# Feed-forward gate and up products: weights stationary for all but 512 columns, activations come out turned

## Chip, cores and metric

The kernel runs on one core of one Trainium2 chip. The metric is the device time of one execution in microseconds; the median of three runs stands for a kernel.

## Reference

A stack of four mixers (retention with sparse attention, a gated recurrence, differential attention, chunked attention) on 256 tokens of 1024 features. Behind each mixer stands a feed-forward layer with 2816 hidden columns, and these four layers are what the change touches. In fp32:

```python
# layers 0 and 1
h = x * rsqrt(mean(x * x, -1) + 1e-6) * g
x = x + (silu(h @ w1) * (h @ w3)) @ w2
# layers 2 and 3: no norm ahead, a layer norm behind
gate, up = split(x @ w_in, 2)
x = layer_norm(ALPHA * x + (silu(gate) * up) @ w_out)
```

## The kernel before, in words

**Split products.** Every fp32 operand is held as a high part that the multiplier takes exactly and a low part that is the remainder, both in the 32-bit type that TensorE multiplies in one pass (fp32r). A product is the sum of three: high x high, low x high, high x low. For weights SyncE loads a chunk of 128 x 1024 values into one of four buffers `raw`, ScalarE writes the high part `whi` (`split`, L1966, into one of six buffers), and GpSimd writes the low part `wlo` (`lo`, L2240). A load waits until the low part of the chunk four before is written; a split waits until the last product with the chunk six before is done. The activations lie turned (features on partitions) as `xh` and `xl`, `[128, 8, 256]` each: eight tiles of 128 features, 256 tokens.

**Stages and units.** The work of TensorE is a list of units (`stream_and_units`, L154), eight stages: the mixers are the even ones, the feed-forward layers 1, 3, 5 and 7. In a feed-forward stage the hidden columns come in blocks of `FFB` (L147), five of 512 and one of 256; for each block gate, then up. A block of 512 columns has four chunks of two feature tiles; its units run all chunks for token tile t = 0, then all for t = 1. `product` (L1019) issues one unit:

```python
for j, kt in enumerate(u.kts):
    e.matmul(o, sh[:, kt, xs], whi[h][:, ws], start=..., stop=False)
    e.matmul(o, sl[:, kt, xs], whi[h][:, ws], start=False, stop=False)
e.wait_ge(s_lo, u.chunk + 1)     # t = 0 only; s_hi ahead of the first, likewise
for j, kt in enumerate(u.kts):
    m = e.matmul(o, sh[:, kt, xs], wlo[h][:, ws], start=False, stop=...)
```

So the activations (128 features x 128 tokens) are the stationary operand, loaded anew for each product, the weights move, and the result has tokens on partitions. Gate results lie in the PSUM tile `G[0]`, up results in `G[1]`, one bank per token tile; `A[0]` and `A[1]` are two more tiles of two banks each.

**Around a block.** `gate_silu` (SI, ScalarE, L2024) takes Silu of the gate with 1/rms of each token as the per-partition scale; `gate_times_up` (HM, VectorE, L1458) multiplies by up (and by 1/rms again in stages 1 and 3); `hidden_turn` (HT, TensorE, L1093) turns the result by fp32 transposes against the identity in `CN`, one per 128 columns and token tile, into `A[t]`; `hidden_hi` (HH, ScalarE, L2035) and `hidden_lo` (HL, VectorE, L1470) write the parts `hh` and `hl`, which are the stationary operands of the output product (block `o`, 22 tiles of 128 hidden columns, two halves of 512 output columns). The next block's first unit waits for SI (gate bank) or HM (up bank); the output product's first unit for the last of them. `residual` (RES, L1405) adds the output to `X`.

**The norm.** In stages 1 and 3 `square` (SQ, L1986) sums squares and `norm_rstd` (RS, L1998) makes 1/rms by a sum, Ln (L1954) and Exp (L1956) on ScalarE, with table loads between; SI loads the Silu table again.

**The order.** It is written out by hand in `PLAN`: one text per stage, one line per unit, with the steps that each engine takes behind that unit. Each engine's stream is the steps of its own kinds in this order; semaphores do the rest. Splits, low parts and loads follow the unit that frees their buffer (`split_after`, L213).

Of the kernel before, what the change touches and what calls it, by code (L numbers as in the profile page):

```python
# [16 lines left out]
D = 1024  # L17
# [22 lines left out]
def blocks_of(width):  # L40
    return [min(512, width - c) for c in range(0, width, 512)]

# [19 lines left out]
    "u0": (D, blocks_of(FF)), "u1": (D, blocks_of(FF)), "u2": (D, blocks_of(FF)), "u3": (D, blocks_of(FF)),  # L62
    "g0": (D, blocks_of(FF)), "g1": (D, blocks_of(FF)), "g2": (D, blocks_of(FF)), "g3": (D, blocks_of(FF)),
# [83 lines left out]
FFB = blocks_of(FF)  # L147
# [7 lines left out]
def stream_and_units():  # L155
# [17 lines left out]
    for st in range(8):  # L173
# [147 lines left out]
11: -RS 0  # L321
12: SI 0 0
14: HM 0 0
15: HT 0 0; HM 0 1; HH 0 0
16: HL 0 0; HT 0 1
17: HH 0 1; HL 0 1
20: SI 1 0
23: SI 1 1
28: HM 1 0; HT 1 0
29: HH 1 0  # L330
30: HL 1 0
32: HM 1 1; HT 1 1
33: HH 1 1; HL 1 1
36: SI 2 0
39: SI 2 1
44: HM 2 0; HT 2 0
45: HH 2 0
46: HL 2 0
48: HM 2 1; HT 2 1
49: HH 2 1; HL 2 1  # L340
52: SI 3 0
55: SI 3 1
60: HM 3 0; HT 3 0
61: HH 3 0
# [12 lines left out]
85: TBL
86: HM 5 0; HT 5 0
87: HH 5 0
88: HL 5 0; HM 5 1; HT 5 1  # L360
89: HH 5 1; HL 5 1
104: B1
105: B2
106: RES 0 0; SQ 0 0; B3; XT 0 0
107: XH 0 0
108: XL 0 0
110: RES 0 1; SQ 0 1; XT 0 1
111: XH 0 1
112: XL 0 1
128: RES 1 0; SQ 1 0; XT 1 0  # L370
129: XH 1 0
130: XL 1 0; RS 0
131: SQ 1 1
# [70 lines left out]
10: -SQ 1 0; -RS 0  # L444
14: SI 0 0
15: HM 0 1
16: HM 0 0; HT 0 0; HT 0 1; HH 0 0
17: HH 0 1; HL 0 0; HL 0 1
20: SI 1 0
23: SI 1 1  # L450
28: HM 1 0; HT 1 0
29: HH 1 0
30: HL 1 0
32: HM 1 1; HT 1 1
33: HH 1 1; HL 1 1
36: SI 2 0
39: SI 2 1
44: HM 2 0; HT 2 0
45: HH 2 0
46: HL 2 0  # L460
48: HM 2 1; HT 2 1
49: HH 2 1; HL 2 1
52: SI 3 0
55: SI 3 1
60: HM 3 0; HT 3 0
61: HH 3 0
62: HL 3 0
# [12 lines left out]
86: HM 5 0; HT 5 0  # L480
87: HH 5 0
88: HL 5 0; HM 5 1; HT 5 1
89: HH 5 1; HL 5 1
106: RES 0 0; SQ 0 0
109: SQ 0 1
110: RES 0 1
128: RES 1 0; SQ 1 0; RS 0
130: AP 0 0; AP 1 0; XT 0 0; XH 0 0
131: XL 0 0; XT 1 0; RES 1 1; XH 1 0; SQ 1 1; RS 1
# [68 lines left out]
16: HM 0 1; HT 0 1  # L558
17: HH 0 1; HL 0 1
20: SI 1 0  # L560
23: SI 1 1
28: HM 1 0; HT 1 0
29: HH 1 0
30: HL 1 0
32: HM 1 1; HT 1 1
33: HH 1 1; HL 1 1
36: SI 2 0
39: SI 2 1
44: HM 2 0; HT 2 0
45: HH 2 0  # L570
46: HL 2 0
48: HM 2 1; HT 2 1
49: HH 2 1; HL 2 1
52: SI 3 0
55: SI 3 1
60: HM 3 0; LB 0; HT 3 0
61: HH 3 0
62: HL 3 0
64: HM 3 1; HT 3 1
65: HH 3 1; HL 3 1  # L580
68: SI 4 0
71: SI 4 1
76: HM 4 0; HT 4 0
77: HH 4 0
78: HL 4 0
80: HM 4 1; HT 4 1
81: HH 4 1; HL 4 1
82: SI 5 0
83: SI 5 1
85: TBL  # L590
86: HM 5 0; HT 5 0; TBM 0
87: HH 5 0
88: HL 5 0; HM 5 1; HT 5 1
89: HH 5 1; HL 5 1
90: LB 1
106: RES 0 0; BN 0 0
110: RES 0 1; BN 0 1
121: TBM 1
128: RES 1 0; BN 1 0
129: AG 0; RS 0  # L600
130: AP 0 0
131: AP 1 0; XT 0 0; XH 0 0; XT 1 0; XL 0 0; RES 1 1
# [59 lines left out]
16: HM 0 1; HT 0 1  # L662
17: HH 0 1; HL 0 1
20: SI 1 0
23: SI 1 1
28: HM 1 0; HT 1 0
29: HH 1 0
30: HL 1 0
32: HM 1 1; HT 1 1
33: HH 1 1; HL 1 1  # L670
36: SI 2 0
39: SI 2 1
44: HM 2 0; HT 2 0
# [24 lines left out]
89: HH 5 1; HL 5 1
106: RES 0 0; BN 0 0
110: RES 0 1; BN 0 1  # L700
128: RES 1 0; BN 1 0
129: AG 0; RS 0
130: AP 0 0
131: AP 1 0; RES 1 1; BN 1 1; AG 1; RS 1; AP 0 1; AP 1 1
# [5 lines left out]
class Tally:  # L710
# [33 lines left out]
def program(nc, a, out):  # L744
    ctx = ExitStack()
    with ctx:
# [14 lines left out]
        xh = sb("xh", [128, 8, 256], R)  # L761
        xl = sb("xl", [128, 8, 256], R)
# [54 lines left out]
        sa = [sb(f"sa{i}", [128, 2, 512], F, ffn) for i in range(2)]  # L817
# [192 lines left out]
        def _(e):  # L1010
# [8 lines left out]
            def product(i):  # L1019
                u = UNITS[i]  # L1020
                wide = u.blk[0] == "o" if isinstance(u.blk, tuple) else False
# [9 lines left out]
                if wide and u.st % 2 and u.bank == 0:  # L1031
                    for kt in u.kts:
                        if kt % 4 == 0:
                            e.wait_ge(S["HL"], nth("HL", u.st, kt // 4, u.t))
# [6 lines left out]
                if u.first:  # L1041
# [21 lines left out]
                for j, kt in enumerate(u.kts):  # L1063
# [3 lines left out]
                    if final:  # L1067
                        m.then_inc(s_unit, 1)

# [23 lines left out]
            def hidden_turn(key):  # L1093
                st, b, t = key
                e.wait_ge(S["HM"], nth("HM", *key))
                if b >= 2:
                    e.wait_ge(S["HL"], nth("HL", st, b - 2, t))
                for i in range(FFB[b] // 128):
                    m = e.transpose(A[t][:, 512 * (b % 2) + 128 * i:512 * (b % 2) + 128 * i + 128],  # L1099
                                    sa[b % 2][:, t, 128 * i:128 * i + 128], ident)  # L1100
# [277 lines left out]
            steps = {"XT": x_turn, "HT": hidden_turn, "MT": mixed_turn, "QT": q_turn, "TT": keys_turn,  # L1378
# [15 lines left out]
        def _(e):  # L1394
# [63 lines left out]
            def gate_times_up(key):  # L1458
                st, b, t = key
                n = FFB[b]  # L1460
# [480 lines left out]
        def _(e):  # L1941
# [371 lines left out]
```

## Time and profile before

| | us |
|---|---|
| median of three runs | 1298.74 (1298.72 to 1298.81) |
| the profiled execution, its span from first to last instruction | 1297.4 |
| TensorE busy with products, in that span | 1283.9 |
| VectorE / ScalarE / GpSimd busy | 398.9 / 724.4 / 1026.7 |

The profiled execution's own time is given as its span only. How to read it: a product's duration in the rows is from its start to its modelled end and overlaps the next one, so sums of durations say more than the engine could do; the distance between starts tells the pace. PE is TensorE, PEld its weight loads, DVE VectorE, ACT ScalarE, POOL GpSimd. A line of the timeline is: start in us, duration in us, engine, line of the kernel, operation, output <- inputs, shapes, count (neighbours of one kind are merged), and in brackets the idle time ahead of it with what ended it.

### The profile page before, as it was taken

How to read it: one execution, taken by the hardware profiler on the slowest of the kernel's cores; microseconds unless marked ns; L12 is line 12 of the kernel's file. 1: busy time of each engine (PE TensorE's matmuls, PEld its weight loads, DVE VectorE, ACT ScalarE, POOL GpSimd, SP SyncE). 2: the span in 40 equal slices, each digit the busy share in tenths (PEclk: the TensorE clock that was granted, in tenths of full speed). 3: DMA queues.
4: the chain of work that ended last, by engine and by line, in shares of the span. 5: the costliest groups of instructions: out<-in, count | busy, mean ns of one | idle time of the engine just before them, and what ended most of it. 6: DMA issues, size and time to landing. Idle time of an engine off the chain costs nothing.

```text
span 1297.4 us, 19281 instructions
## 1 busy us (share of the span) xinstructions
PE 1283.9 (99%) x7398; PEld 1058.8 (82%) x7398; DVE 398.9 (31%) x830; ACT 724.4 (56%) x1271; POOL 1026.7 (79%) x874
## 2 busy tenths in 40 slices
PE   9999999999999999999999999999999999999997
PEld 7877888888888878888887787888887888888886
DVE  3565411121166752101005655010103254311102
ACT  6756564454688867554435675444434565544531
POOL 6666788888977548888888777888889977888884
PEclk9999999999999999999999999999999999999999
DMA  8543476665644425656666444666665744666652
GB/s 283 156 127 116 135 237 188 179 182 190 180 149 144 131 75 183 189 179 189 187 191 199 144 147 150 207 191 197 196 195 171 224 150 139 195 202 188 194 176 84
DMA packets 63115, 224.90 MB, mean 173 GB/s; under 512 B 7344, under 2 KB 7984, under 8 KB 63024
## 3 DMA queue, kind: packets, MB, share of 16 engines
q1 hardware_dynamic: 62736, 223.57, 56.6%
q8 instruction: 59, 0.97, 0.3%
q14 instruction: 32, 0.26, 0.1%
q10 hardware_dynamic: 288, 0.10, 0.0%
HBM read 222.59 MB, written 1.05 MB: 172 GB/s over the span
## 4 chain that ended last, share of the span: by engine, by line
PE 94%; POOL 3%; DMA 1%; ACT 1%; DVE 1%; issue 0%; ACTq 0%; DVEq 0%
PE G L1059 27%; PE G L1066 27%; PE G L1060 27%; POOL wlo L2246 3%; PE A L1099 1%; PE A L1173 1%; PE A L1209 1%; PE A L1087 1%; PE A L1233 1%; PE A L1351 0%; PE A L1331 0%; PE A L1312 0%; PE A L1358 0%; DMA raw<-in_w_a 0%; DMA CP<-in_cols 0%
## 5 line engine op out<-in xcount | busy, mean ns | idle before, releaser
L2246 POOL TENSOR_TENSOR wlo<-raw,whi 128x256 fp32r<-128x256 f32 (+2 forms) x866 | 1017.2, 1213 | 253.0 <-ACT whi L1971 252.6
L1971 ACT ACTIVATE whi<-raw 128x1024 fp32r<-128x1024 f32 x403 | 423.3, 1058 | 316.0 <-PE G L1066 298.2
L1059 PE MATMUL G<-whi,xh 128*128 128x512 f32 (+2 forms) x1200 | 459.3, 386 | 4.0 <-DVE xl L1426 2.6
L1060 PE MATMUL G<-whi,xl 128*128 128x512 f32 (+2 forms) x1200 | 448.4, 377 | 0.0
L1066 PE MATMUL G<-wlo,xh 128*128 128x512 f32 (+2 forms) x1200 | 349.8, 377 | 0.2 <-POOL wlo L2246 0.2
L1059 PEld LDWEIGHTS G<-whi,xh 128*128 128x128 f32 x1200 | 225.9, 188 | 47.9 <-issue 6.9
L1060 PEld LDWEIGHTS G<-whi,xl 128*128 128x128 f32 x1200 | 226.1, 188 | 37.6
L1066 PEld LDWEIGHTS G<-wlo,xh 128*128 128x128 f32 x1200 | 218.1, 188 | 43.6 <-POOL wlo L2246 0.6
L1059 PE MATMUL G<-whi,hh 128*128 128x512 f32 x352 | 137.8, 391 | 0.0
L1060 PE MATMUL G<-whi,hl 128*128 128x512 f32 x352 | 137.1, 390 | 0.0
L1066 PE MATMUL G<-wlo,hh 128*128 128x512 f32 x352 | 108.4, 389 | 0.0
L1066 PEld LDWEIGHTS G<-wlo,hh 128*128 128x128 f32 x352 | 66.1, 188 | 13.9
L1060 PEld LDWEIGHTS G<-whi,hl 128*128 128x128 f32 x352 | 66.1, 188 | 13.4
L1059 PEld LDWEIGHTS G<-whi,hh 128*128 128x128 f32 x352 | 66.1, 188 | 13.3
L1465 DVE SCALAR_TENSOR_TENSOR sa<-G,SM,sa 128x512 f32<-128x512 f32 (+1 forms) x24 | 16.8, 705 | 170.4 <-PE G L1066 156.7
L1468 DVE TENSOR_TENSOR sa<-G,sa 128x512 f32<-128x512 f32 (+1 forms) x24 | 15.5, 647 | 163.3 <-PE G L1066 163.3
L1476 DVE TENSOR_TENSOR hl<-A,hh 128x512 fp32r<-128x512 f32 (+1 forms) x48 | 31.0, 647 | 90.6 <-ACT hh L2040 90.6
L1059 PE MATMUL G<-whi,mh 128*128 128x512 f32 x128 | 51.9, 406 | 0.0
L1060 PE MATMUL G<-whi,ml 128*128 128x512 f32 x128 | 50.0, 391 | 0.0
L1409 DVE SCALAR_TENSOR_TENSOR G<-X,G 128x512 f32<-128x512 f32 x16 | 11.1, 692 | 109.6 <-PE G L1066 109.6
L1409 DVE SCALAR_TENSOR_TENSOR X<-X,G 128x512 f32<-128x512 f32 x16 | 10.9, 687 | 106.2 <-PE G L1066 106.1
L1066 PE MATMUL G<-wlo,mh 128*128 128x512 f32 x128 | 39.6, 390 | 0.0
(352 smaller groups left out, 1162.8 us busy)
## 6 DMA issues: line engine op xcount, KB each, us to landing
raw<-in_g SPq DMA_DIRECT2D x88, 512.0 KB, 4.0
raw<-in_u SPq DMA_DIRECT2D x88, 512.0 KB, 4.0
raw<-in_d SPq DMA_DIRECT2D x88, 512.0 KB, 4.1
raw<-in_w_h SPq DMA_DIRECT2D x32, 512.0 KB, 3.6
raw<-in_w_e SPq DMA_DIRECT2D x24, 512.0 KB, 3.7
raw<-in_w_a SPq DMA_DIRECT2D x24, 512.0 KB, 3.7
raw<-in_w_b SPq DMA_DIRECT2D x24, 512.0 KB, 3.6
raw<-in_w_eo SPq DMA_DIRECT2D x8, 512.0 KB, 3.5
```

The source lines that it names most:

```text
L1059: e.matmul(o, sh[:, kt, xs], whi[h][:, ws], start=u.first and j == 0, stop=False)
L1060: e.matmul(o, sl[:, kt, xs], whi[h][:, ws], start=False, stop=False)
L1066: m = e.matmul(o, sh[:, kt, xs], wlo[h][:, ws], start=False, stop=u.stop and final)
L1087: m = e.transpose(A[t][:, 512 * b + 128 * i:512 * b + 128 * i + 128], X[:, t, 512 * b + 128 * i:512 * b + 128 * i + 128], ident)
L1099: m = e.transpose(A[t][:, 512 * (b % 2) + 128 * i:512 * (b % 2) + 128 * i + 128], sa[b % 2][:, t, 128 * i:128 * i + 128], ident)
L1173: m = e.matmul(tile[:, at:at + nk], qs[i], ks[i], start=not mask, stop=True, skip_group_check=True)
L1409: e.scalar_tensor_tensor(out=x if st < 4 else ps, in0=x, scalar=1.0 if st < 4 else ALPHA, in1=ps, op0=ALU.mult, op1=ALU.add).then_inc(S["R ...
L1465: e.scalar_tensor_tensor(out=s_, in0=ps, scalar=rstd[st - 1, t], in1=s_, op0=ALU.mult, op1=ALU.mult).then_inc(S["HM"], 1)
L1468: e.tensor_tensor(s_, ps, s_, ALU.mult).then_inc(S["HM"], 1)
L1476: e.tensor_tensor(hl[sl], ps, hh[sl].bitcast(F), ALU.subtract).then_inc(S["HL"], 1)
L1971: e.activation(whi[c % NH][:, 0:n], raw[c % NR][:, 0:n], ACT.Copy).then_inc(s_hi, 1)
L2246: m = e.tensor_tensor(wlo[c % NH][:, i:j], raw[c % NR][:, i:j], whi[c % NH][:, i:j].bitcast(F), ALU.subtract)
```

## The change

Block 0 (512 columns) stays as it was. The other 2304 hidden columns come in 18 slices of 128 (`FFB`, `TURNED`), one chunk of 128 x 1024 per slice and matrix: eight feature tiles of 128 columns. For these the slice of weights is the stationary operand and the tokens move: `xh` and `xl` become halves of one tensor `xx` (`[128, 8, 512]`), and a slice is one unit of eight products of 512 columns (high weights with both parts) and eight of 256 (low weights with the high part). The result has hidden columns on partitions, 256 columns of main part and 256 of the remainder side by side in one bank; four banks for gate and four for up take turns. For each slice ScalarE copies the remainder out (GX, UX), VectorE adds it (GA, HU), ScalarE takes Silu (SG), VectorE multiplies (HU), ScalarE and VectorE write the parts (HB, HW) of `hh` and `hl` directly. In stages 1 and 3, 1/rms of a token is now needed along the free axis: VectorE scales the identity by it (DR), TensorE multiplies by ones (RM), ScalarE copies the row (RV), and GA multiplies it in. The up branch's 1/rms moves to the output: `residual` takes it as its scalar.

```diff
+FFB = [512] + [128] * ((FF - 512) // 128)
+TURNED = range(1, len(FFB))
...
                 for j, name in enumerate((f"g{i}", f"u{i}")):
                     parts, at[j] = feed(name, D, width, at[j])
-                    block(st, (name[0], blk), parts, width, j, D)
+                    if blk in TURNED:
+                        (c, kts), = parts
+                        units.append(Unit(st, (name[0], blk), c, 0, kts, width, j, True, True))
+                    else:
+                        block(st, (name[0], blk), parts, width, j, D)
...
 10: -SQ 1 0
-11: -RS 0
+11: -RS 0; DR 0; DR 1
 12: SI 0 0
+13: RM; RV
 14: HM 0 0
 15: HT 0 0; HM 0 1; HH 0 0
-16: HL 0 0; HT 0 1
-17: HH 0 1; HL 0 1
-20: SI 1 0
...
+16: HL 0 0; HT 0 1; GX 1; GA 1
+17: HH 0 1; HL 0 1; SG 1; UX 1; HU 1
+18: HB 1; HW 1; GX 2; GA 2
+19: SG 2; UX 2; HU 2
...
+50: HB 17; HW 17; GX 18; GA 18
+51: SG 18; UX 18; HU 18
+52: HB 18; HW 18; TBL
...
-10: -SQ 1 0; -RS 0
+10: -SQ 1 0; -RS 0; DR 0; DR 1
+12: RM; RV
 14: SI 0 0
...
-        xh = sb("xh", [128, 8, 256], R)
-        xl = sb("xl", [128, 8, 256], R)
+        xx = sb("xx", [128, 8, 512], R)
+        xh, xl = xx[:, :, 0:256], xx[:, :, 256:512]
...
+        def turned_bank(key, part):
+            _, blk = key
+            tiles, at = ((A, 512), (G, 0), (G, 512), (A, 0))[(blk - 1) % 4]
+            return tiles[part][:, at:at + 512]
...
+                    elif u.st % 2 and wide:
+                        last = max(b for b in TURNED if (b - 1) % 4 == 1 + u.t)
+                        e.wait_ge(S["HW" if u.bank else "SG"], nth("HW" if u.bank else "SG", u.st, last))
...
+            def turned_product(u):
+                st, (kind, blk) = u.st, u.blk
+                part = 0 if kind == "g" else 1
+                h, o = u.chunk % NH, turned_bank((st, blk), part)
+                e.wait_ge(s_hi, u.chunk + 1)
+                if blk > 4:
+                    e.wait_ge(S["HW" if part else "SG"], nth("HW" if part else "SG", st, blk - 4))
+                elif blk == 4:
+                    e.wait_ge(S["HL"], nth("HL", st, 0, part))
+                elif blk > 1:
+                    e.wait_ge(S["HM" if part else "SI"], nth("HM" if part else "SI", st, 0, blk - 2))
+                elif part == 0 and st < 4:
+                    e.wait_ge(S["RV"], nth("RV", st))
+                for kt in u.kts:
+                    e.matmul(o[:, :], whi[h][:, 128 * kt:128 * kt + 128], xx[:, kt, :], start=kt == 0, stop=False)
+                e.wait_ge(s_lo, u.chunk + 1)
+                for kt in u.kts:
+                    m = e.matmul(o[:, 0:256], wlo[h][:, 128 * kt:128 * kt + 128], xx[:, kt, 0:256], start=False,
+                                 stop=kt == u.kts[-1])
+                m.then_inc(s_unit, 1)
+
+            def rstd_rows(key):
+                e.wait_ge(S["DR"], max(nth("DR", key[0], t) for t in range(2)))
+                e.matmul(A[0][:, 512:768], ones[:, :], spread[:, :], start=True, stop=True).then_inc(S["RM"], 1)
...
+                if st in (1, 3):
+                    e.wait_ge(S["RS"], nth("RS", st - 1, t))
+                    e.scalar_tensor_tensor(out=x, in0=ps, scalar=rstd[st - 1, t], in1=x, op0=ALU.mult,
+                                           op1=ALU.add).then_inc(S["RES"], 1)
+                    return
...
+            def spread_rstd(key):
+                st, t = key
+                e.wait_ge(s_unit, BEGIN[st])
+                e.wait_ge(S["RS"], nth("RS", st - 1, t))
+                if nth("DR", *key) == min(nth("DR", st, i) for i in range(2)):
+                    e.memset(ones[:, :], 1.0)
+                e.tensor_scalar(spread[:, 128 * t:128 * t + 128], ident, rstd[st - 1, t], None, ALU.mult
+                                ).then_inc(S["DR"], 1)
+
+            def gate_sum(key):
+                st, blk = key
+                o = turned_bank(key, 0)[:, 0:256]
+                e.wait_ge(S["GX"], nth("GX", *key))
+                if st > 4:
+                    e.tensor_tensor(o, o, sg[:, blk % 4, :], ALU.add).then_inc(S["GA"], 1)
+                    return
+                e.tensor_tensor(o, o, sg[:, blk % 4, :], ALU.add).then_inc(s_dve, dv.up())
+                e.wait_ge(S["RV"], nth("RV", st))
+                own()
+                e.tensor_tensor(o, o, rows[:, :], ALU.mult).then_inc(S["GA"], 1)
...
+            def rstd_copy(key):
+                e.wait_ge(S["RM"], nth("RM", *key))
+                e.activation(rows[:, :], A[0][:, 512:768], ACT.Copy).then_inc(S["RV"], 1)
+
+            def gate_rest(key):
+                st, blk = key
+                if blk > 4:
+                    e.wait_ge(S["HU"], nth("HU", st, blk - 4))
+                e.wait_ge(s_unit, ENDS[st, ("g", blk), 0])
+                e.activation(sg[:, blk % 4, :], turned_bank(key, 0)[:, 256:512], ACT.Copy).then_inc(S["GX"], 1)
```

## Rows read from the trace of the kernel before

**Rows 1.** The page's busy times (us, share, instructions) by engine, and TensorE's granted clock in tenths.

```profile
PE 1283.9 (99%) x7398; PEld 1058.8 (82%) x7398; DVE 398.9 (31%) x830; ACT 724.4 (56%) x1271; POOL 1026.7 (79%) x874
...
PEclk9999999999999999999999999999999999999999
```

**Rows 2.** The page's chain that ended last, shares of the span by engine.

```profile
PE 94%; POOL 3%; DMA 1%; ACT 1%; DVE 1%; issue 0%; ACTq 0%; DVEq 0%
```

**Rows 3.** Timeline of TensorE, stage 1, second block: first and thirty-seventh of its products.

```profile
182.35 0.39 PE L1059 MATMUL G<-whi,xh 128*128 128x512 f32 x1
...
190.51 0.39 PE L1059 MATMUL G<-whi,xh 128*128 128x512 f32 x1
```

**Rows 4.** Timeline of all engines, stage 1: the 256-wide block and its end.

```profile
272.24 0.28 PE L1059 MATMUL G<-whi,xh 128*128 128x256 f32 x1
272.24 0.19 PEld L1060 LDWEIGHTS G<-whi,xl 128*128 128x128 f32 x1
...
273.68 0.28 PE L1059 MATMUL G<-whi,xh 128*128 128x256 f32 x1
...
276.29 0.64 PE L1066 MATMUL G<-wlo,xh 128*128 128x256 f32 x4
...
276.77 0.40 PE L1059 MATMUL G<-whi,hh 128*128 128x512 f32 x1
```

**Rows 5.** Timeline of TensorE around one group of four transposes of the hidden activations.

```profile
191.87 0.60 PE L1099 MATMUL A<-CN,sa 128*128 128x128 f32 x4
192.23 0.48 PE L1059 MATMUL G<-whi,xh 128*128 128x512 f32 x1
192.54 0.40 PE L1060 MATMUL G<-whi,xl 128*128 128x512 f32 x1
...
193.70 0.40 PE L1059 MATMUL G<-whi,xh 128*128 128x512 f32 x1
```

**Rows 6.** Timeline of TensorE, retention scores: fp32 products of 256 columns.

```profile
125.64 0.60 PE L1268 MATMUL A<-W 128*128 128x256 f32 x2
126.07 0.38 PE L1269 MATMUL A<-W 128*128 128x128 f32 x2
```

**Rows 7.** Timelines of ScalarE and TensorE, stage 1: the norm's last step, unit 14's start.

```profile
169.40 0.20 ACT L1956 ACTIVATE SM<-SM 128x1 f32<-128x1 f32 x1
...
170.52 0.39 PE L1059 MATMUL G<-whi,xh 128*128 128x512 f32 x1
```

**Rows 8.** Timeline of all engines, stage 3, from unit 13 to the second block.

```profile
517.44 0.39 PE L1059 MATMUL G<-whi,xh 128*128 128x512 f32 x1
517.67 0.20 ACT L1956 ACTIVATE SM<-SM 128x1 f32<-128x1 f32 x1
...
521.37 0.69 ACT L2032 ACTIVATE sa<-G,SM 128x512 f32<-128x512 f32 x1
...
522.21 0.47 PE L1059 MATMUL G<-whi,xh 128*128 128x512 f32 x1 [0.53 <-ACT sa L2032]
```

**Rows 9.** Groups by line and shape: count, busy us, mean ns of one, idle before.

```profile
L1857 DVE MEMSET A<- 128x128 f32 x13 | 2.1, 165 | 0.3
L1588 DVE TENSOR_SCALAR W<-A,SM 128x128 f32<-128x128 f32 x8 | 2.9, 406 | 0.4
L1476 DVE TENSOR_TENSOR hl<-A,hh 128x256 fp32r<-128x256 f32 x8 | 3.4, 425 | 15.5 <-ACT hh L2040 15.5
L2040 ACT ACTIVATE hh<-A 128x256 fp32r<-128x256 f32 x8 | 3.0, 376 | 2.2 <-PE A L1099 2.2
L1971 ACT ACTIVATE whi<-raw 128x1024 fp32r<-128x1024 f32 x400 | 420.8, 1060 | 313.7 <-PE G L1066 298.0 <-DMA raw<-in_g 3.9 <-DMA raw<-in_u 2.8
```

**Rows 10.** Timelines of GpSimd and VectorE, stage 1: low parts, and the recurrence's bound.

```profile
172.62 9.48 POOL L2246 TENSOR_TENSOR wlo<-raw,whi 128x1024 fp32r<-128x1024 f32 x4 [3.14 <-ACT whi L1971]
...
276.46 4.77 POOL L2246 TENSOR_TENSOR wlo<-raw,whi 128x1024 fp32r<-128x1024 f32 x2 [0.86 <-ACT whi L1971]
...
279.34 2.96 DVE L1753 TENSOR_TENSOR HN<-HN 128x1024 f32<-128x1024 f32 x1
```

More of the change, by code:

```diff
@@ L557 @@
 14: HL 0 0
[L558 to L602, printed above, removed]
+16: HM 0 1; HT 0 1; GX 1; GA 1
+17: HH 0 1; HL 0 1; SG 1; UX 1; HU 1
+18: HB 1; HW 1; GX 2; GA 2
+19: SG 2; UX 2; HU 2
+20: HB 2; HW 2; GX 3; GA 3
+21: SG 3; UX 3; HU 3
+22: HB 3; HW 3; GX 4; GA 4
+23: SG 4; UX 4; HU 4
+24: HB 4; HW 4; GX 5; GA 5
+25: SG 5; UX 5; HU 5
+26: HB 5; HW 5; GX 6; GA 6
+27: SG 6; UX 6; HU 6
+28: HB 6; HW 6; GX 7; GA 7
+29: SG 7; UX 7; HU 7
+30: HB 7; HW 7; GX 8; GA 8
+31: SG 8; UX 8; HU 8
+32: HB 8; HW 8; GX 9; GA 9
+33: SG 9; UX 9; HU 9
+34: HB 9; HW 9; GX 10; GA 10
+35: SG 10; UX 10; HU 10
+36: HB 10; HW 10; GX 11; GA 11
+37: SG 11; UX 11; HU 11
+38: HB 11; HW 11; GX 12; GA 12
+39: SG 12; UX 12; HU 12
+40: HB 12; HW 12; LB 0; GX 13; GA 13
+41: SG 13; UX 13; HU 13
+42: HB 13; HW 13; GX 14; GA 14
+43: SG 14; UX 14; HU 14
+44: HB 14; HW 14; GX 15; GA 15
+45: SG 15; UX 15; HU 15
+46: HB 15; HW 15; GX 16; GA 16
+47: SG 16; UX 16; HU 16
+48: HB 16; HW 16; GX 17; GA 17
+49: SG 17; UX 17; HU 17
+50: HB 17; HW 17; TBM 0; GX 18; GA 18
+51: SG 18; UX 18; HU 18
+52: HB 18; HW 18; TBL
+54: LB 1
+70: RES 0 0; BN 0 0
+74: RES 0 1; BN 0 1
+85: TBM 1
+92: RES 1 0; BN 1 0
+93: AG 0; RS 0
+94: AP 0 0
+95: AP 1 0; XT 0 0; XH 0 0; XT 1 0; XL 0 0; RES 1 1
 """,
@@ L816, in program @@
         hl = sb("hl", [128, 22, 256], R, ffn)
-        sa = [sb(f"sa{i}", [128, 2, 512], F, ffn) for i in range(2)]
+        sa = sb("sa", [128, 2, 512], F, ffn)
+        sg = sb("sg", [128, 4, 256], F, ffn)
+        su = sb("su", [128, 4, 256], F, ffn)
+        ones = sb("ones", [128, 128], F, ffn)
+        spread = sb("spread", [128, 256], F, ffn)
+        rows = sb("rows", [128, 256], F, ffn)
         ffn.close()
@@ L1020, in product @@
                 u = UNITS[i]
+                if u.width == 128:
+                    return turned_product(u)
                 wide = u.blk[0] == "o" if isinstance(u.blk, tuple) else False
@@ L1095, in hidden_turn @@
                 e.wait_ge(S["HM"], nth("HM", *key))
[L1096 to L1100, printed above, removed]
+                for i in range(4):
+                    m = e.transpose(A[t][:, 128 * i:128 * i + 128], sa[:, t, 128 * i:128 * i + 128], ident)
                 m.then_inc(S["HT"], 1)
@@ new lines, in hidden_made, with turned_hidden_lo @@
+            def hidden_made(key):
+                st, blk = key
+                o = turned_bank(key, 1)[:, 0:256]
+                e.wait_ge(S["UX"], nth("UX", *key))
+                e.tensor_tensor(o, o, su[:, blk % 4, :], ALU.add).then_inc(s_dve, dv.up())
+                e.wait_ge(S["SG"], nth("SG", *key))
+                own()
+                e.tensor_tensor(o, o, sg[:, blk % 4, :], ALU.mult).then_inc(S["HU"], 1)
+            def turned_hidden_lo(key):
+                st, blk = key
+                e.wait_ge(S["HB"], nth("HB", *key))
+                e.tensor_tensor(hl[:, blk + 3, :], turned_bank(key, 1)[:, 0:256], hh[:, blk + 3, :].bitcast(F),
+                                ALU.subtract).then_inc(S["HW"], 1)
```

324 lines of the change are left out of this document (160 added, 164 removed), and 4 rows, old and new, of the table SIGNALS.

## The prediction

> **What bounds the kernel now.** I read the page first. TensorE is busy 99% of a span of 1297.4 us, at the full clock in all 40 slices [rows 1]. The chain that ended last is 94% TensorE [rows 2]. A moment taken off TensorE's own stream is therefore a moment off the span, and a wait put into it comes on top; work on the other engines counts only where TensorE would wait for it. So the prediction needs the true price of a product, which is not its listed duration (0.39 us, overlapped with the next) but the distance from start to start.
>
> The timeline gives that. From 182.35 to 190.51 us TensorE issues 36 products of 512 columns: 8.16 / 36 = **0.2267 us** each [rows 3]. That stretch holds units with t = 0, whose two waits (for the weights' high part and their low part) are long satisfied, and the rhythm doesn't break at them. In the last, 256-wide block of a stage 12 products take 273.68 - 272.24 = 1.44 us, **0.120 us** each [rows 4]. Halving the columns does not halve the price: each product has a fixed part of 2 x 0.120 - 0.2267 = 0.0133 us. Each has its own weight load, listed at 0.19 us; the load starts together with the product ahead of it and runs under it, and even at 0.120 us spacing nothing is added. Going from width 256 to 512 is free as well: four products from 276.29, the next kind at 276.77, that is 4 x 0.120 [rows 4].
>
> **Term 1, the products.** Take 128 weight columns of one matrix (gate or up), all tokens. Before, in a 512-wide block: 48 products per 512 columns, so 12 x 0.2267 = 2.720 us. After: 8 products of 512 (high weights times both parts) and 8 of 256 (low weights times the high part): 8 x 0.2267 + 8 x 0.120 = 2.773 us. The streamed columns are the same, 6144; four more fixed parts cost 0.053 us. For the last 256 columns the old form took 24 x 0.120 = 2.880 us, so there the new one saves 0.107 us. Over the four feed-forward stages: 4 x 2 x 16 = 128 slices at +0.0533 and 16 at -0.1067: 6.83 - 1.71 = **+5.1 us**. The 128-wide stationary tile and both widths are shapes the trace shows; only which operand is the weight changes, and I take the same spacing.
>
> **Term 2, the transposes removed.** The hidden activations of columns 512 to 2815 come out turned, so hidden_turn stays for block 0 alone. Removed per stage: 8 groups of four and 2 groups of two. One group of four, from the transpose at 191.87 to the unit after next at 193.70, makes a unit last 1.83 instead of 6 x 0.2267 = 1.36 us: 0.47 us, of which 0.36 is the transposes and the rest a slow restart (0.31 from the first product to the second, 192.23 to 192.54) [rows 5]. A group of two I put at half. 4 x (8 x 0.47 + 2 x 0.235) = **-16.9 us**, all on TensorE's stream, nothing hides it now.
>
> **Term 3, the new row of norms.** In stages 1 and 3 the gate now needs 1/rms along the free axis: VectorE spreads it over a diagonal (DR: a memset and two scalings of 128x128), TensorE multiplies by ones (RM), ScalarE copies (RV). RM is one fp32 product of 128x256: two such with nothing between take 126.07 - 125.64, so 0.215 us [rows 6], plus 0.09 of slow restart: 0.3 per stage. Its wait is new, and everything behind it on TensorE's queue (the rest of block 0, then the turned blocks) waits along. In stage 1 the last step of the norm on ScalarE starts at 169.40 and lasts 0.20 us; TensorE reaches RM at 170.52 [rows 7]. In stage 3 the same step ends at 517.87, but RM stands one unit earlier, at 517.44 [rows 8]. DR: a memset of 128x128 is 0.165 us; a scaling of 128x128 from SBUF isn't in the rows, so I bound it by the memset (0.165) and by the one that reads PSUM (0.406) [rows 9], and take 0.25, nearer the memset as both sides are in SBUF. 0.165 + 2 x 0.25 and about 0.2 for two hand-overs (estimated from 521.37 + 0.69, the end of the Silu, to 522.21) make 0.87 (0.7 to 1.2): stage 1 is ready at 170.47, no wait; stage 3 at 518.74, a stall of 1.3 us (1.1 to 1.6). What goes there: TensorE now loses 0.7 us in stage 3 before the second block, for the Silu that frees its bank (start 522.21, due 517.44 + 3 x 1.36 = 521.52) [rows 8]; the new second block writes another bank, so this goes, with its 0.09 restart. What is late next on ScalarE is RV, with a split and the Silu of block 0 behind it; RV is due three units (4.1 us) later and that Silu 9 us later, so nothing follows. Sum: 2 x 0.3 + 1.3 - 0.8 = **+1.1 us** (0.9 to 1.6).
>
> **What I cost at nothing, and its cover.** Per pair of turned slices TensorE works 2 x 2.773 = 5.55 us. ScalarE: two splits of 1.06 and four passes of 128x256 at 0.38 = 3.6 us. VectorE: five passes at 0.425 = 2.1 us. GpSimd: two low parts of 2.37 = 4.7 us [rows 9, 10], as many as before. Banks and copies rotate over four slices, so a chain has three slices (16 us) to end in. The tightest place is the output product: its first bank is freed by the Silu of the last gate slice. From that slice's end: 0.2 hand-over, copy 0.38, add and multiply 0.425 each, Silu 0.38, and small gaps make 2.0 us, 2.2 if a split stands ahead, against 2.77 us of the up slice that covers it; without cover it costs the excess, four times. The loads keep size and number (512 KB), in the queue's same order; each buffer is now held for one slice instead of a whole block, so they start earlier. Residuals take the norm in place of 1.0 in the same instruction.
>
> **Sum:** 5.1 - 16.9 + 1.1 = -10.7 us. The durations come from the profiled execution (1297.4 us of span); the median, 1298.74 us, stands 1.3 above it, which I leave as it is: **1288.0 us**.
>
> **Rivals.**
> - *Weights that can't be loaded ahead.* The weight load is now the instruction behind the waits for both parts. If it stops being pulled ahead there, each of the 2 x 144 half-slices opens with a hiccup. Its price by the nearest row is the slow restart, 0.09 us: 288 x 0.09 = 26 us, 1314 us, slower. It decides from 10.7 / 288 = 0.037 us per half-slice. For it: in the old blocks a wait never guarded a load that reads the awaited data. Against it: the old t = 0 units carry the same waits without a break [rows 3], and the weights are split six buffers ahead. 0.11, of which 0.04 ends within the measurement.
> - *Every load in the open.* The load would follow its product instead of running under it: 4 more loads of 0.19 per slice, 144 x 0.76 = +109, less 15.8 of terms 2 and 3: 1392 us. The rows speak against it plainly: a load runs under the product ahead at either width [rows 4]. The Trainium skill, TensorE: Matmul & The Clock Gate, section "The mechanism", says that a load overlaps a running product only if they use different row groups; by that rule these full-height loads would lie open, and this trace disagrees at both widths. 0.01.
> - *Late seams.* VectorE's spread in stages 1 and 3 is held up, or the output product waits for its Silu. A VectorE pass over SBUF operands alone that began at 279.34 took 2.96 us and ended 1.07 us after GpSimd's pass did (276.46 + 4.77 = 281.23) [rows 10]. The Trainium skill, SBUF - State Buffer, section "Who interferes with whom", says that the two share a port pair that one of them holds for a whole instruction; the row agrees. If each spread meets a GpSimd pass, it loses up to 2.37 us, twice: 1288.0 + 4.7 = 1292.7 us. Against it: GpSimd is idle for 3.14 us ahead of 172.62 [rows 10], and in stage 3 the split that would start it now stands behind RV. 0.12.
>
> **How the numbers follow.** My forecast has 0.76, the three rivals 0.11, 0.01 and 0.12. No change by measurement is 0.2%, 2.6 us. Faster: 0.76 + 0.12 = 0.88; within: 0.04; slower: 0.07 + 0.01 = 0.08. The range reaches down by the bounds of the sum (0.02 on 40 transposes' groups, 0.2 on the seams, and 0.7 should stage 3 show none of its stall) to 1285.5 and up over the late seams to 1294.0; above it lie the first two rivals, 0.12.
>
> **What would show it.** After the change: transposes from sa 32 instead of 176; products of 512 columns in the turned blocks spaced 0.227 and of 256 0.120, without a break where a slice changes; an idle of about 1.3 us ahead of the product by ones in stage 3 and none in stage 1; no wait at the first output product; GpSimd still near 2.37 us a pass. A spacing over 0.13 for the 256-wide products, or a gap of 0.04 at every slice, would prove the sum wrong.

## The result and the profile after

The changed kernel takes **1292.82 us** (median of five, 1291.71 to 1295.53) beside 1298.74 (1298.68 to 1299.27) for the one before: ratio 0.9959, 95% interval 0.9948 to 0.9969. It is faster, by 5.9 us where 10.7 were forecast. Two things stand out before any reading: nearly half of the gain is missing, and the runs of the changed kernel spread over 3.8 us where those of before spread over 0.6.

The profiled execution took 1292.82 us, its span is 1291.0. Its page: busy times with counts, the granted clock, and the chain that ended last.

```profile
PE 1275.3 (99%) x7642; PEld 1065.2 (83%) x7642; DVE 486.0 (38%) x1080; ACT 773.4 (60%) x1481; POOL 1030.8 (80%) x874
...
PEclk9999999999999999999999999999999999999999
...
PE 94%; POOL 2%; ACT 1%; DMA 1%; DVE 1%; issue 0%; SPq 0%; ACTq 0%; DVEq 0%
```

TensorE is still the bound, at the full clock in every slice of the page, and 94% of the chain, as before [rows 1, 2]. VectorE and ScalarE have 87 and 49 us more work than before; but for the spread in stage 3, below, TensorE doesn't wait for it.

**A turned slice.** Timeline of TensorE, stage 1, one slice of 128 weight columns and the start of the next:

```profile
225.00 2.00 PE L1105 MATMUL G<-xx,whi 128*128 128x512 f32 x8
226.84 1.12 PE L1108 MATMUL G<-xx,wlo 128*128 128x256 f32 x8
227.79 0.40 PE L1105 MATMUL G<-xx,whi 128*128 128x512 f32 x1
```

The slice takes 227.79 - 225.00 = 2.79 us, 2.793 as a mean of three neighbours (from 180.31 to 188.69), where 2.773 was forecast. The 256-wide half is as forecast: 0.95 / 8 = 0.119 us. The 512-wide half is not: 1.84 / 8 = **0.230 us** against 0.2267 [rows 3]. No single gap makes this up: the first five distances are 0.228 to 0.236 us, the last three 0.227.

**The seams.** Timeline of TensorE, the product by ones (L1115) and the product behind it, in stage 1 and in stage 3:

```profile
170.62 0.59 PE L1115 MATMUL A<-spread,ones 128*128 128x256 f32 x2
170.86 0.59 PE L1079 MATMUL G<-whi,xx 128*128 128x512 f32 x1
...
516.88 0.70 PE L1115 MATMUL A<-spread,ones 128*128 128x256 f32 x2 [1.21 <-DVE spread L1527]
517.23 0.58 PE L1079 MATMUL G<-whi,xx 128*128 128x512 f32 x1
```

No wait in stage 1, 1.21 us in stage 3 (1.3 forecast); the old wait of 0.53 us for the Silu [rows 8] is gone, and the first output product (275.28) follows the last slice without idle time. Timeline of GpSimd in stage 1, and the group of the transposes that are left:

```profile
223.88 2.40 POOL L2353 TENSOR_TENSOR wlo<-raw,whi 128x1024 fp32r<-128x1024 f32 x1 [0.40 <-ACT whi L2053]
```

```profile
L1144 PE MATMUL A<-CN,sa 128*128 128x128 f32 x32 | 4.6, 272 | 0.0
```

GpSimd's pass takes 2.40 us and it has 0.40 us to spare each time [rows 10]; the transposes are 32 in place of 176.

**By stage**, from the starts of each stage's first product: the gate and up products of stages 1, 3, 5 and 7 took 126.18, 126.92, 127.20 and 126.36 us and take 124.59, 126.02, 125.16 and 124.31: -6.6 us. The output products take 0.27, 0.28, 0.27 and 0.28 us less: -1.1. So the four feed-forward layers gain 7.7 us. And one stage that the change doesn't touch loses: the first products of the third mixer (stage 4, by w_a) took 87.27 us and take **88.74**, +1.5. The rest is -0.1, and the spans differ by 6.4.

**The stall of stage 4.** Timelines of TensorE, ScalarE and SyncE's queue, in this order:

```profile
717.21 0.44 PE L1253 MATMUL A<-CN,W 128*128 128x128 f32 x2 [2.20 <-DVE W L1675]
...
707.19 1.06 ACT L2053 ACTIVATE whi<-raw 128x1024 fp32r<-128x1024 f32 x1 [0.72 <-PE G L1086]
712.52 1.06 ACT L2053 ACTIVATE whi<-raw 128x1024 fp32r<-128x1024 f32 x1 [4.27 <-DMA raw<-in_w_a]
...
713.96 0.33 ACT L2201 ACTIVATE A<-A,SM 128x128 f32<-128x128 f32 x1
...
702.65 1.09 SPq L953 DMA_DIRECT2D LC<-in_lng  x1
703.78 0.43 SPq L954 DMA_DIRECT2D LC<-in_lnb  x1
705.05 11.73 SPq L949 DMA_DIRECT2D raw<-in_w_a  x5
```

Read it from the top. TensorE waits 2.20 us for softmax weights. The Exps that make them (713.96) stand on ScalarE behind a rounding of weights that itself waited 4.27 us for a load. That load was issued at 705.05, behind two row broadcasts for the later layer norm (512 KB each), and landed 7.4 us after its issue. In the kernel before the same load landed in 5.4 us and TensorE waited 0.16. One small thing is odd: the first broadcast's issue took 1.09 us on the queue, where it took 0.43 before. Timelines of TensorE and SyncE's queue, before:

```profile
718.90 0.44 PE L1209 MATMUL A<-CN,W 128*128 128x128 f32 x2 [0.16 <-DVE W L1594]
...
706.34 0.43 SPq L936 DMA_DIRECT2D LC<-in_lng  x1
```

### The profile page after: what moved, and what is told of

Its sections match the earlier page's. It is cut to its first block, busy times and chain, and to the rows that moved or that the text cites. A ratio compares the mean times of both kernels' runs of the same rounds, so it can differ in the third digit from the quotient of the medians.

```text
span 1291.0 us, 20471 instructions
## 1 busy us (share of the span) xinstructions
PE 1275.3 (99%) x7642; PEld 1065.2 (83%) x7642; DVE 486.0 (38%) x1080; ACT 773.4 (60%) x1481; POOL 1030.8 (80%) x874
## 4 chain that ended last, share of the span: by engine, by line
PE 94%; POOL 2%; ACT 1%; DMA 1%; DVE 1%; issue 0%; SPq 0%; ACTq 0%; DVEq 0%
PE G L1079 17%; PE G L1086 17%; PE G L1080 17%; PE G L1105 10%; PE A L1105 10%; PE A L1108 5%; PE G L1108 5%; POOL wlo L2353 2%; PE A L1217 1%; PE A L1253 1%; PE A L1134 1%; DMA raw<-in_w_a 1%; PE A L1277 1%; PE A L1395 0%; PE A L1356 0%; PE A L1375 0%
## 5 line engine op out<-in xcount | busy, mean ns | idle before, releaser
L1079 PE MATMUL G<-whi,xx 128*128 128x512 f32 (+1 forms) x560 | 224.4, 401 | 3.5 <-DVE xx L1475 2.4
L1080 PE MATMUL G<-whi,xx 128*128 128x512 f32 (+1 forms) x560 | 216.8, 388 | 0.0
L1086 PE MATMUL G<-wlo,xx 128*128 128x512 f32 (+1 forms) x560 | 171.3, 388 | 0.2 <-POOL wlo L2353 0.2
L1105 PE MATMUL A<-xx,whi 128*128 128x512 f32 x576 | 144.6, 393 | 0.0
L1105 PE MATMUL G<-xx,whi 128*128 128x512 f32 x576 | 144.2, 392 | 0.0
L1079 PEld LDWEIGHTS G<-whi,xx 128*128 128x128 f32 x560 | 105.3, 188 | 27.8 <-issue 5.7
L1086 PEld LDWEIGHTS G<-wlo,xx 128*128 128x128 f32 x560 | 104.4, 188 | 23.0 <-POOL wlo L2353 0.6
L1080 PEld LDWEIGHTS G<-whi,xx 128*128 128x128 f32 x560 | 105.4, 188 | 18.5
L1105 PEld LDWEIGHTS A<-xx,whi 128*128 128x128 f32 x576 | 103.7, 189 | 18.7
L1105 PEld LDWEIGHTS G<-xx,whi 128*128 128x128 f32 x576 | 103.6, 189 | 18.5
L1108 PE MATMUL G<-xx,wlo 128*128 128x256 f32 x576 | 80.3, 282 | 0.0
L1108 PE MATMUL A<-xx,wlo 128*128 128x256 f32 x576 | 80.3, 282 | 0.0
```

Source lines behind the costliest of these rows:

```text
L1079: e.matmul(o, sh[:, kt, xs], whi[h][:, ws], start=u.first and j == 0, stop=False)
L1105: e.matmul(o[:, :], whi[h][:, 128 * kt:128 * kt + 128], xx[:, kt, :], start=kt == 0, stop=False)
L1108: m = e.matmul(o[:, 0:256], wlo[h][:, 128 * kt:128 * kt + 128], xx[:, kt, 0:256], start=False, stop=kt == u.kts[-1])
```

## The experiments

All times are medians; the kernel before took 1298.8 to 1299.0 us beside each. At that median its spans are 1297.0 to 1297.2 us, 1.8 below; the execution profiled ahead of the prediction (span 1297.4) was so some 0.4 us long, and a difference of spans against it comes out that much larger.

### The transposes alone

```diff
-28: HM 1 0; HT 1 0
+28: HM 1 0
...
```

> The kernel before, without the 144 transposes of the hidden activations of blocks 1 to 5 (left out of the computation; the copies behind them read what the bank holds). By term 2 they cost 16.9 us of TensorE's stream, so 1281.8 us; if the slow restart belongs to something else than the transposes (0.11 of each 0.47), only 12.9 us, 1285.8 us; if other work hides behind them, nothing, 1298.7 us.

Without these 144 transposes, **1281.72 us** (1281.41 to 1282.09; 0.9869, 0.9854 to 0.9883): -17.06 us, stage 4 at 87.08 and a narrow spread. Term 2 (-16.9) holds.

### Low-weight products as wide as the others

```diff
-                    m = e.matmul(o[:, 0:256], wlo[h][:, 128 * kt:128 * kt + 128], xx[:, kt, 0:256], start=False,
+                    m = e.matmul(o[:, :], wlo[h][:, 128 * kt:128 * kt + 128], xx[:, kt, :], start=False,
```

> The changed kernel, with the low weights' products also 512 columns wide (both parts of all tokens), so no product of 256 columns is left in the turned slices. Theory W (a product of 512 columns runs at 0.23 us only after narrower ones, else at 0.227): 16 x 0.2267 = 3.63 us per slice. Theory T (the passes of ScalarE and VectorE over PSUM slow the products) or S (weights as the stationary operand are slower): 16 x 0.23 = 3.68 us or more. Time by W about 1293 + 144 x 0.83 = 1413 us, by T or S 1420 us.

One execution: 1412.83 us. Timeline of TensorE, stage 1:

```profile
183.73 1.98 PE L1108 MATMUL G<-xx,wlo 128*128 128x512 f32 x8
185.55 1.98 PE L1105 MATMUL G<-xx,whi 128*128 128x512 f32 x8
187.36 1.98 PE L1108 MATMUL G<-xx,wlo 128*128 128x512 f32 x8
189.17 0.39 PE L1105 MATMUL G<-xx,whi 128*128 128x512 f32 x1
```

Each half-slice takes 1.81 us, 0.2267 a product. With one width alone the extra is gone, and neither the seam between two half-slices nor the stationary weights cost anything. The 0.230 comes from the change of width.

### Fewer changes of width

The high-weight products of gate and up run back to back, then the low-weight ones of both.

```diff
+                if part == 0 and blk < len(FFB) - 1:
+                    return
+                for v in ((UNITS[UNITS.index(u) - 1],) if part and blk < len(FFB) - 1 else ()) + (u,):
+                    h, o = v.chunk % NH, turned_bank((st, blk), 0 if v.blk[0] == "g" else 1)
...
```

> The changed kernel, with the high products of a gate and an up slice back to back (16 of 512 columns), then the low products of both (16 of 256): about half the changes from 256 to 512 columns (19 instead of 36 per stage). If the slow spacing after a change ends within eight products: 68 x 0.027 = 1.8 us faster than the changed kernel. If it lasts as long as the turned blocks do (theories T and S, or W with a long stretch): no difference. If the later end of the gate slices makes a wait: slower, up to 2 us per stage.

**1291.63 us** (1291.01 to 1293.14; 0.9947, 0.9932 to 0.9961). Timeline of TensorE, stage 1:

```profile
185.59 3.82 PE L1105 MATMUL G<-xx,whi 128*128 128x512 f32 x16
189.25 2.08 PE L1112 MATMUL G<-xx,wlo 128*128 128x256 f32 x16
191.16 0.63 PE L1105 MATMUL A<-xx,whi 128*128 128x512 f32 x2
```

Sixteen wide products take 3.66 us, 0.03 over 16 x 0.2267. So the extra belongs to the first products behind a change of width. With half as many changes each feed-forward stage gained 0.31 us, 1.2 in all (1.8 expected).

### The product by ones two units later in stage 3

```diff
-12: RM; RV
-14: SI 0 0
+14: RM; RV; SI 0 0
```

> The changed kernel, with the product by ones and the copy of its row two units later in stage 3 (behind unit 14). If the idle of 1.2 us ahead of that product in stage 3 is the wait for the spread, it goes: 1.2 us off the span, nothing else moves. If it only moves to the second block (its copy comes late) or to the Silu behind it: no difference.

1292.92 us (1290.83 to 1293.77; 0.9952, 0.9936 to 0.9969). Stage 3's gate and up products fell from 126.02 to 124.54 us, so the stall is as sized, but stage 4 rose to 90.19 and took it back. This moved the question to stage 4.

### The two broadcasts elsewhere

```diff
-                if c == first[4] + 12:
+                if c == first[4] + 20:
                     e.wait_ge(S["AP"], 4)
                     gb_rows(0)
```

> The changed kernel with one edit: the two row broadcasts of the layer norm (gains and shifts, 512 KB each) are issued behind the 21st weight load of stage 4, in place of the 13th. Theory D (the stall of stage 4 comes from these two transfers: they lie between two weight loads, the second of which lands 7.4 us after its issue, ScalarE's next rounding waits 4.27 us for it, the Exps of the scores queue behind it): the products by w_a in stage 4 take 87.2 us as before the change, in place of 88.74, no wait of TensorE for the softmax over 0.3 us is left, the time falls by 1.5 us to about 1291.3, and the spread of the runs narrows from 3.8 us to under 1. Theory Q (the stall follows from the changed kernel itself, whose ScalarE or GpSimd comes late into stage 4, whatever the transfers do): stage 4 stays at 88.7 and the time at 1292.8.

**1290.43 us** (1290.16 to 1290.75; 0.9935, 0.9922 to 0.9949). Stage 4's products take 86.49 us: 2.25 less, 0.6 below the kernel before. The spread is gone with the stall.

The same edit in the kernel before:

> The kernel before the change with the same edit (broadcasts behind the 21st weight load of stage 4). Theory D: there the load behind the broadcasts already lands in time but for a wait of TensorE of 0.16 us, so the time moves by 0.2 us at most, and the products of stage 4 stay at 87.1 to 87.3 us. If it gains over 1 us, then the broadcasts cost both kernels the same and are no part of the change.

1298.88 us (0.9999, 0.9990 to 1.0008), stage 4 at 87.07. And one load earlier there (`first[4] + 11`):

> The kernel before the change with the broadcasts behind the 12th weight load of stage 4, one load (2.8 us) earlier than there. Theory P (how long the broadcasts take hangs on the moment at which they meet the other transfers; the changed kernel only brings them 0.57 us nearer to the start of the stage): here too one of the loads behind them lands some 2 us later than the 5.5 us of before, or TensorE's wait for the softmax grows from 0.16 us towards 2. Theory R (in a kernel with the old products they are never slow): the landing stays at 5.5 us and the time at 1298.7.

1298.88 us (0.9999, 0.9990 to 1.0008), stage 4 at 87.06; the broadcasts landed in 4.5 and 6.1 us, the load behind them in 5.4. Theory P falls as far as the weight loads go: meeting them one load earlier costs nothing. In stage 4 the broadcasts harm only the changed kernel, and in the old one and these two variants of it their issues take 0.43 us each. So what holds the issue up in the changed kernel?

### Three edits together

Pairs, the product by ones two units later, and the broadcasts behind the 21st load.

> The changed kernel with three edits together: the high-weight products of gate and up back to back and then the low-weight ones of both (measured alone 1.2 us), the product by ones of stage 3 two units later (1.5 us in its stage, which stage 4 took back), and the two broadcasts behind the 21st weight load. If the three costs are separate: 1292.8 - 1.2 - 1.5 - 1.5 = 1288.6 us, with stage 3's gate and up products at 124.2 and stage 4's at 87.2 us. If the stall of stage 4 has another source than the broadcasts: 1290 to 1291.6.

**1288.21 us** (1288.00 to 1288.82; 0.9918, 0.9905 to 0.9932), the fastest of the kernels that do the whole computation: stage 3 at 124.51, stage 4 at 86.47. The three costs are separate and add.

### What meets the broadcasts

The answer was in the DMA view. Queues of the changed kernel, first in the 0.4 us from 702.2, then in the 2 us from there, with microseconds from issue to landing:

```profile
q8 instruction: 1, 0.02, 14.5%
...
q8 instruction: 1, 0.02, 2.9%
...
LC<-in_lng SPq DMA_DIRECT2D x1, 512.0 KB, 6.1
LC<-in_lnb SPq DMA_DIRECT2D x1, 512.0 KB, 7.3
```

Queue 8 carries instructions: 61 transfers, 1.00 MB in the span. Whose they are the row doesn't say; TensorE has by far the most, 15,284 listed products and weight loads. One such block holds a DMA engine for 2.9% of 16 x 2 us = 0.93 us, and it starts at 702.45, 0.2 us ahead of the first broadcast's issue. Blocks and broadcasts' issues, start and length of each in us, in ten cases where an issue was slow (blocks from the trace's DMA records, issues from SyncE's timeline; those not named lie in stage 4, and the runs are described above):

| kernel | block starts | takes | issue starts | takes |
|---|---|---|---|---|
| before, stage 6 | 1009.26 | 0.97 | 1009.24 | 1.33 |
| before, broadcasts at 20, stage 6 | 1008.88 | 1.35 | 1008.84 | 1.77 |
| before, broadcasts at 11, stage 6 | 1009.07 | 1.16 | 1009.03 | 1.57 |
| without transposes, stage 6 | 995.71 | 0.95 | 996.01 | 1.02 |
| changed | 702.45 | 0.93 | 702.65 | 1.09 |
| low 512 wide | 762.19 | 0.96 | 762.57 | 0.95 |
| pairs | 701.36 | 0.96 | 701.86 | 0.83 |
| product by ones later | 700.86 | 0.96 | 700.99 | 1.20 |
| broadcasts at 20 | 728.49 | 1.50 | 728.45 | 1.90 |
| three edits | 726.96 | 1.19 | 726.95 | 1.57 |

Whenever the issue began, it ends 0.34 to 0.37 us after the block does; so do the other five issues of broadcasts that took over 0.5 us in these traces. Blocks of 1.16 to 1.50 us go with issues of 1.57 to 1.90. The block that met the broadcasts at 20 shows as 1.50 us in the 2 us from 728.4:

```profile
q8 instruction: 1, 0.02, 4.7%
```

So moving the broadcasts didn't free them of the block. It put them where TensorE doesn't wait for the loads behind them, as in stage 6 of the kernel before. In the kernel before the block came at 713.5, seven microseconds late for the broadcasts of stage 4. If the blocks are TensorE's, then the change, which alters the number of its instructions, moves the place where each falls. To test this without moving a load or a broadcast, TensorE's program was made longer at its very start, where it waits for x anyway:

```diff
-            keep_awake(8)
+            keep_awake(4)
+            for _ in range(18):
+                e.matmul(G[1][0:32, 0:32], PJ0[:, 0, 0:32], PJ0[:, 0, 0:32], start=True, stop=True)
```

> The changed kernel with one edit ahead of all its work: of the eight 128-wide products that TensorE does on a constant tile while it waits for the first rows of x, four go and 18 of 32x32 come, so its program is 14 fp32 products (56 instructions) longer at that point, and each later transfer of its instructions (queue 8, 16 KB, 256 instructions) comes some 28 products, 6.3 us, earlier: 696.1 in place of 702.4 us. The broadcasts and the loads stay where they are. Theory F (the stall of stage 4 comes from such a transfer that starts 0.25 us ahead of the first broadcast's issue): the two issues take 0.43 us each, the load behind them lands in about 5.4 us in place of 7.4, the products by w_a in stage 4 take 86.5 us in place of 88.74 and the time is 1290.4 as with the broadcasts moved. Theory G (it comes from the broadcasts, whatever TensorE's program transfers do): stage 4 stays at 88.7 and the time at 1292.8.

**1290.74 us** (1290.63 to 1290.97; 0.9937, 0.9924 to 0.9949). The block starts at 696.98. Timelines of SyncE's queue and ScalarE, then the landings from the DMA view:

```profile
702.87 0.43 SPq L953 DMA_DIRECT2D LC<-in_lng  x1
703.34 0.43 SPq L954 DMA_DIRECT2D LC<-in_lnb  x1
...
710.47 1.06 ACT L2055 ACTIVATE whi<-raw 128x1024 fp32r<-128x1024 f32 x1 [1.99 <-DMA raw<-in_w_a]
```

```profile
LC<-in_lng SPq DMA_DIRECT2D x1, 512.0 KB, 4.4
LC<-in_lnb SPq DMA_DIRECT2D x1, 512.0 KB, 5.8
```

The same broadcasts at the same place now cost nothing: stage 4 at 86.46 us. And the block moved with TensorE's program, so it is TensorE's. The Trainium skill, Runtime: NRT & Kernel Launch, section "Instruction fetch mechanics", says that instructions come in 16 KiB blocks of 256 by the engine's own DMA queue, and that crossing into a block is mostly hidden. The size agrees with this trace (1.00 MB / 61, and 61 x 256 = 15,616 beside the 15,284); here one block was not hidden, and cost 2.3 us by way of a late load and ScalarE.

The reverse, in the kernel before, with 26 small products (88 instructions more):

> The kernel before the change with the same kind of edit, four 128-wide products replaced by 26 of 32x32: 22 products (88 instructions) more, so that the transfer of TensorE's instructions of 713.5 us comes some 44 products earlier, at about 705.95, 0.4 us ahead of the first broadcast's issue at 706.34. Theory F: the first broadcast's issue is held to about 1.34 us past the start of that transfer (it takes some 0.95 us in place of 0.43), the broadcasts land in 6 and 7.3 us in place of 4.5 and 5.7, the load behind them in about 7 in place of 5.4, TensorE waits for the softmax 1.5 to 2.3 us in place of 0.16, stage 4's products by w_a take 88.5 to 89.3 us in place of 87.1 to 87.3, and the time is 1300.3 to 1301.2: the old kernel gets the stall of the changed one. If the transfer misses the issue by its place, nothing moves. Theory G: 1298.9.

1299.51 us (1.0005, 0.9996 to 1.0013), stage 4 at 87.06: a miss, as the block came at 700.7 instead of 705.95. The place of a block doesn't go by the count of instructions alone there. With 16 small ones:

> Control for the run with 26: the kernel before with four 128-wide products replaced by 16 of 32x32, 12 products more; the transfer then comes at about 709.4 us, 2.5 us behind both broadcasts' issues and between two loads' issues. Theory F: nothing moves, stage 4's products by w_a at 87.1 to 87.3 us, the time 1298.9. If it is slower by over 0.5 us, it is the added products or the transfers anywhere, not the meeting of the two, that cost.

1299.03 us (1.0001, 0.9992 to 1.0010), stage 4 at 87.06, the block at 703.3 (709.4 expected), with no effect. Between these, 10 and 9 small products:

> The kernel before the change with four 128-wide products at its start replaced by 10 of 32x32: 6 products (24 instructions) more. Without any, the transfer of TensorE's instructions next to the broadcasts starts at about 713; with 12 more it was seen at 703.05 and with 22 at 700.5, so 6 more should put it at about 705.7 to 706, inside the 0.9 us ahead of the first broadcast's issue at 706.4. Theory F: that issue is held to 1.34 us past the transfer's start, the broadcasts land in about 6 and 7.3 us in place of 4.5 and 5.7, and the load behind them in about 7 in place of 5.4; TensorE's wait for the softmax goes from nothing to between 0.5 and 2.3 us, and the products by w_a in stage 4 to 87.6 to 89.3 us in place of 87.06. Theory G: 87.06 and 1298.9. If the transfer misses the issue by its place, the run says nothing of either.

> The same with 9 of 32x32: 5 products (20 instructions) more, which puts the transfer some 0.45 us later than with 6, at about 706.2. Theory F as there if it starts ahead of one of the two broadcasts' issues by under 0.9 us (706.4 and 706.85); else nothing moves.

Both show the stall. With 10 the block starts at 706.05: 1303.19 us, ratio 1.0026 (1.0015 to 1.0037), runs from 1300.09 to 1305.10, stage 4 at **89.47** us (87.6 to 89.3 expected). Timelines of SyncE's queue and ScalarE, then the wait of TensorE, then the load's landing from the DMA view:

```profile
706.18 1.20 SPq L936 DMA_DIRECT2D LC<-in_lng  x1
707.42 0.43 SPq L937 DMA_DIRECT2D LC<-in_lnb  x1
...
716.23 1.06 ACT L1973 ACTIVATE whi<-raw 128x1024 fp32r<-128x1024 f32 x1 [4.45 <-DMA raw<-in_w_a]
```

```profile
PE A L1209 <- DVE W L1596: 2.4, 1, 2.4
```

```profile
raw<-in_w_a SPq DMA_DIRECT2D x1, 512.0 KB, 7.6
```

The old kernel has the changed kernel's stall, row by row; the issue again ends 0.37 us after the block. With 9 the block starts at 705.60, the issue takes 0.81 us, TensorE waits 1.8 us, stage 4 takes 90.49: 1302.58 us, ratio 1.0034 (1.0013 to 1.0055), runs from 1299.68 to 1311.88. Stage 4 lost 3.4 us here where the wait accounts for 1.8. Windows of 2 us (busy times of PE, PEld, DVE, ACT, POOL; granted clock; DMA share; GB/s), then TensorE's timeline:

```profile
718.00:720.00 2.00, 0.45 (x6) 0.05 (x2) 1.35 (x5) 0.48 (x4) 1.54 (x3) 1.00 0.71 246
720.00:722.00 2.00, 1.78 (x6) 1.49 (x7) 1.30 (x2) 0.67 (x3) 0.00 (x0) 0.60 0.61 182
722.00:724.00 2.00, 2.00 (x7) 1.57 (x6) 0.54 (x2) 1.26 (x6) 0.00 (x0) 0.55 0.22 88
724.00:726.00 2.00, 2.00 (x11) 1.62 (x10) 1.82 (x5) 0.95 (x1) 0.00 (x0) 1.00 0.00 0
```

```profile
721.01 0.63 PE L1060 MATMUL G<-whi,xl 128*128 128x512 f32 x1
721.44 0.63 PE L1059 MATMUL G<-whi,xh 128*128 128x512 f32 x1
721.86 0.63 PE L1060 MATMUL G<-whi,xl 128*128 128x512 f32 x1
```

Behind the wait the granted clock is at its lower level (1.2 of 2.4 GHz) for most of some 3 us, and products are 0.43 us apart: another 1.6 us. The same shows in the run with the product by ones later (granted clock 0.79, 0.50 and 0.85 from 714 to 720, stage 4 at 90.19), and not in the profiled execution of the changed kernel, whose wait was longer than the 1.8 us here. So the stall costs 2.3 us, or 3.4 to 3.7 where the clock falls behind it. That this is the spread of the changed kernel's runs (1291.7 to 1295.5) is argued, not shown, for the longest of them have no profile. For it: kernels with the stall spread over 2.1 to 12.2 us, those without over 0.2 to 1.3. Against it: one of the 19 executions of the kernel before beside the last two runs took 1303.82 us, where the other 18 lie between 1298.70 and 1299.16, and it has no profile either.

## Why the prediction was right or wrong

**What bounds the kernel** was right, and so were the direction and the means: TensorE's stream is the time, and taking transposes off it pays.

**Term 2**, -16.9 us: -17.06 measured.

**Term 3**, +1.1, had the right steps and came out at +1.6. The product by ones didn't wait in stage 1, the spread of stage 3 was ready 0.88 us behind the norm's last step (0.87 forecast, though the row cited for two hand-overs gives 0.15 for one), and the old wait went with its restart. Two sizes were low. The product by ones costs 0.48 us and not 0.3: block 0 of stage 1 runs from 150.59 to 173.60 before and from 150.69 to 174.18 after. And moving it out of the stall gave 1.48 us back in stage 3, which is the stall (1.3 forecast) and its slow restart. 2 x 0.48 + 1.48 - 0.8 = 1.64.

**Term 1 was mis-sized**, and this is the step that failed: "Going from width 256 to 512 is free as well". It is not: a slice takes 2.793 us and not 2.773. The run without transposes gives the whole term. From the first product behind block 0 to the first output product it takes 99.03 and 99.05 us in stages 5 and 7, the changed kernel 100.98 in both. That is 1.94 us a stage, **+7.8 us** in four where +5.1 was forecast. The trace of before had it: I read one distance behind the 256-wide block, its last product to the first of 512 [rows 4], and stopped. The starts behind that one, at 276.77:

```profile
277.01 0.40 PE L1060 MATMUL G<-whi,hl 128*128 128x512 f32 x1
277.24 0.39 PE L1059 MATMUL G<-whi,hh 128*128 128x512 f32 x1
277.47 0.40 PE L1060 MATMUL G<-whi,hl 128*128 128x512 f32 x1
277.70 0.62 PE L1066 MATMUL G<-wlo,hh 128*128 128x512 f32 x2
```

They are 0.93 / 4 = 0.233 us apart. With 2.7 us from term 1, 0.5 from term 3 and -0.2 from term 2, the -10.7 forecast become the -7.7 measured in the feed-forward layers.

**What the sum left out**: stage 4, which it left at nothing. The stall of 2.3 us there, less 0.6 us that the start of that stage gained (87.06 to 86.47 without the stall; 0.23 us of this is a wait for the residual that went, the rest was not followed up), and less the wait of 0.16 us that the profiled execution of before had, makes the +1.5. The prediction said that the loads "keep size and number (512 KB), in the queue's same order", and they do; it looked at data and never at the program, which is moved by DMA as well. Had the stall not been there, 1290.4 to 1290.7 us, as the two runs without it show.

The account: -10.7 + 2.7 + 0.5 - 0.2 + 1.5 = -6.2, against -6.4 between the two spans and -5.9 between the medians. That the time lies inside the range of 1285.5 to 1294.0 is luck: its upper part was there for late seams, and none was late. The lower end doesn't follow from its terms as written either: 40 x 0.02 + 0.2 + 0.7 = 1.7, which reaches 1286.3.

**The rivals.** *Weights that can't be loaded ahead*: fell. The extra is 0.020 us a slice, spread over the first five distances of the wide products, and gone with equal widths (seams included). *Every load in the open*: fell, as the rows said. *Late seams*: fell, no spread was late and the first output product waited for nothing; its time, 1292.7, came close to the result for another reason.

## What to carry to other kernels

Read the pace of a mixed pattern over a whole period of it, not at the first distance behind a change: here wide products behind narrower ones came back to their pace after five. Where a stage that a change leaves alone gets slower, compare it row by row, the short queue issues and instruction transfers included: a change in the number of instructions moves every later block of the program, and a load that was just in time can come 2 us late by it. Side transfers that can go anywhere, such as rows needed 90 us later, belong where no load behind them is waited for: at 20 the block still met them and the issue took 1.90 us, yet stage 4 took 86.49.

## What was not expected of the hardware

- A block of TensorE's instructions (16 KB, 0.88 to 1.92 us on one DMA engine in these cases) that meets a broadcast's issue holds that issue until 0.34 to 0.37 us after the block's end: all fifteen broadcasts' issues that met a block took 0.54 to 1.90 us instead of 0.43. In stage 4 a held broadcast landed 1 to 2 us later. The Trainium skill, DMA: Bandwidth & Descriptors, section "Queues, rings and completion order", says that a DMA engine takes turns between queues by whole packets; a block as one packet of 0.93 us, as the rows list it, agrees. Why these issues wait, when 349 of 352 issues of weight loads that met a block took their usual 0.33 us, no run shows.
- Products of 512 columns are 0.230 us apart over eight behind 256-wide ones and 0.2267 among themselves; the cause was not looked for.
- Behind a wait of about 2 us the granted clock fell to its lower level in two of the six profiled stalls. What decides it stays open.
